# Weight splits and residual loads reordered at a hand-over between two matrix products

## The edit

ScalarE makes the high parts of weight tiles 4 and 5 ahead of the last tile's tap_gate, and those of activation tiles 4 and 5 after its silu. VectorE splits weight tiles 0 to 3 between the evacuations of the last up tile, and 4 and 5 ahead of its taps; before, 0 and 1 stood between the evacuations and 2 to 5 between and after the taps. The sync queue issues the eight loads of the residual XR (512 KB each) in one block ahead of d_load(8); before, they stood one by one beside d_load(12) to d_load(19). The u_loads 10 and 11 move into that block, and the u_loads from 12 on are issued one step further ahead of their weight tiles than before.

```diff
 (act_ff1)
             else:
-                for w in range(4):
+                for w in range(6):
                     d_high(w)
-                    u_high(w)
+                    if w < 4:
+                        u_high(w)
             tap_gate(PLAIN + n)
-        d_high(4)
-        u_high(4)
         tap_value(NFF - 1)
-        d_high(5)
-        u_high(5)
         silu(NFF - 1)
...
-            if 6 <= w < 22:
+            if 4 <= w < 22:
                 u_high(w)
 (dve_ff1)
             if more:
                 s_sums(n + 1)
+            else:
+                d_low(0)
             shared_end(n)
             if more:
                 s_lows(n + 1, 0, 1)
+            else:
+                d_low(1)
+                d_low(2)
             gate_end(n)
             if more:
                 s_lows(n + 1, 2)
             else:
-                d_low(0)
+                d_low(3)
             value(n)
             if more:
                 s_lows(n + 1, 3)
-            else:
-                d_low(1)
         value_end(NQ - 1)
+        for w in range(4, 6):
+            d_low(w)
         taps(0, NFF - 1)
-        d_low(2)
-        d_low(3)
         taps(1, NFF - 1)
-        d_low(4)
         gated(NFF - 1)
-        d_low(5)
 (sp_ff1)
         d_load(7)
         spill(NFF - 1)
         u_load(8)
-        d_load(8)
         u_load(9)
-        for w in range(9, 88):
+        for n in range(NT):
+            q.wait_ge(S.prd1, 7 * NQ)
+            q.dma(self.XR[:, n, :], self.io["s_x1"][n, :, :]).then_inc(S.dxr, 16)
+            if n in (1, 3):
+                u_load(10 + n // 2)
+        for w in range(8, 88):
             d_load(w)
-            if w < 21:
-                u_load(w + 1)
-            if 12 <= w < 20:
-                q.wait_ge(S.prd1, 7 * NQ)
-                q.dma(self.XR[:, w - 12, :], self.io["s_x1"][w - 12, :, :]).then_inc(S.dxr, 16)
+            if 8 <= w < 18:
+                u_load(w + 4)
             if 29 <= w < 51:
                 u_load(w - 7)
```

## What the kernel has to compute

```python
h2 = rms_norm(x, norm2_g[l])
up = h2 @ w_up[l].astype(h2.dtype)                # 1024 -> 2 x 2816
up = causal_depthwise_conv(up, ffn_dw_w[l])       # width 3
gate, val = jnp.split(up, 2, axis=-1)
x = x + (jax.nn.silu(gate) * val) @ w_down[l].astype(up.dtype)   # 2816 -> 1024
```

## Baseline

| | us |
|---|---|
| median of 3 runs | 2821.41 (2820.09 to 2825.44) |
| profiled execution | 2820.09 |
| its span | 2818.3 |
| TensorE (PE) busy | 2757.9 (98%) |
| VectorE (DVE) busy | 1682.3 (60%) |
| ScalarE (ACT) busy | 1107.9 (39%) |
| GpSimd (POOL) busy | 536.6 (19%) |

### One profiled run, no edit

How to read it: one execution, slowest core, us unless ns; L and a number is a source line. 1 busy time by engine, 2 the same in 40 slices (tenths; PEclk the granted TensorE clock), 3 DMA queues, 4 the chain that set the end, 5 groups by cost and what they waited for, 6 DMA issues and landing times.

```text
span 2818.3 us, 32003 instructions
## 1 busy us (share of the span) xinstructions
PE 2757.9 (98%) x12631; PEld 2236.1 (79%) x12631; DVE 1682.3 (60%) x2143; ACT 1107.9 (39%) x1548; POOL 536.6 (19%) x459
## 2 busy tenths in 40 slices
PE   9999999999999999999999999999999999999998
PEld 7877668788888788888878888666787888888887
DVE  6776554689999743333334444666638776775244
ACT  4312542343333443221236565655345222224332
POOL 1223111000110342111002223123422000004431
PEclk9999999999999999999999999999999999999999
DMA  3225532434444564345523322665642222225553
GB/s 122 83 74 147 143 76 101 141 100 125 129 125 122 170 219 131 122 144 170 195 82 97 106 73 81 202 181 164 215 162 105 83 90 77 82 81 191 168 165 105
DMA packets 131973, 362.59 MB, mean 129 GB/s; under 512 B 17384, under 2 KB 22120, under 8 KB 131824
## 3 DMA queue, kind: packets, MB, share of 16 engines
q1 hardware_dynamic: 111856, 304.21, 33.8%
q0 software_dynamic: 19968, 56.34, 6.9%
HBM read 280.62 MB, written 79.86 MB: 128 GB/s over the span
## 4 chain that ended last, share of the span: by engine, by line
PE 80%; DVE 10%; ACT 4%; issue 3%; DMA 2%; POOL 1%; SPq 0%; DVEq 0%; POOLq 0%; ACTq 0%
PE ps L215 79%; DVE cacc L186 1%; ACT PB L180 1%; PE ps L218 1%; DVE cv L186 1%; POOL ga L183 1%; DVE PB L186 1%; DVE tl L183 0%; DVE YA L183 0%; DMA raw<-in_w_win 0%; DVE ub L183 0%; DMA pwr<-in_w_up 0%; DVE AL L186 0%; DVE stk L183 0%; DVE sqacc L183 0%
## 5 line engine op out<-in xcount | busy, mean ns | idle before, releaser
L215 PE MATMUL ps<-AH,wh 128*128 128x512 f32 (+1 forms) x1104 | 445.9, 404 | 18.7 <-DVE T L183 5.7
L215 PE MATMUL ps<-AH,wl 128*128 128x512 f32 (+1 forms) x1104 | 431.6, 391 | 0.0
L215 PE MATMUL ps<-AL,wh 128*128 128x512 f32 (+1 forms) x1104 | 431.1, 390 | 0.0
L215 PEld LDWEIGHTS ps<-AH,wh 128*128 128x128 f32 (+1 forms) x1104 | 206.4, 187 | 73.0 <-issue 12.3
L215 PE MATMUL ps<-stk,stk 128*128 128x512 f32 (+3 forms) x832 | 242.3, 406 | 11.8 <-DVE small L195 5.9
L215 PEld LDWEIGHTS ps<-AH,wl 128*128 128x128 f32 (+1 forms) x1104 | 206.2, 187 | 46.6
L215 PEld LDWEIGHTS ps<-AL,wh 128*128 128x128 f32 (+1 forms) x1104 | 206.6, 187 | 44.3 <-issue 2.9
L215 PEld LDWEIGHTS ps<-stk,stk 128*128 128x128 f32 x832 | 146.7, 190 | 80.1 <-issue 32.6
L215 PE MATMUL ps<-euh,ewt 128*128 128x512 f32 x640 | 198.9, 391 | 4.1 <-DVE ewt L183 4.1
L183 DVE TENSOR_TENSOR wl<-raw,wh 128x1024 fp32r<-128x1024 f32 (+1 forms) x76 | 112.8, 1485 | 150.8 <-ACT wh L180 135.6
L180 ACT ACTIVATE wh<-raw 128x1024 fp32r<-128x1024 f32 (+3 forms) x123 | 120.8, 983 | 116.5 <-PE ps L215 103.3
(11 more groups left out here) (314 smaller groups left out, 6141.3 us busy)
## 6 DMA issues: line engine op xcount, KB each, us to landing
ewr<-in_dn SPq DMA_DIRECT2D x88, 256.0 KB, 3.1
dwr<-in_dn SPq DMA_DIRECT2D x88, 256.0 KB, 2.9
pwr<-in_w_up SPq DMA_DIRECT2D x38, 512.0 KB, 4.2
swr<-in_w_gu SPq DMA_DIRECT2D x38, 512.0 KB, 3.7
raw<-in_w_w2in SPq DMA_DIRECT2D x32, 512.0 KB, 4.3
scr_u<-cv SPq DMA_DIRECT2D x22, 512.0 KB, 2.6
eur<-scr_u SPq DMA_DIRECT2D x44, 256.0 KB, 3.4
scr_u<-uu SPq DMA_DIRECT2D x22, 512.0 KB, 5.0
```

The lines of the kernel that those rows point to most:

```text
L215: return Issued(self, self.e.matmul(out, l, r, start=start, stop=stop))
```

## Measured

Run time went up by 0.98%.

The changed kernel takes 2850.56 us (median of 4 runs, 2846.18 to 2852.07) against 2821.57 us: ratio 1.0098, 95% interval 1.0081 to 1.0115. It is slower by 29.0 us, outside the predicted range. The profiled execution took 2849.58 us, its span is 2847.8 us, 29.5 more than before.

What follows compares the result with a forecast made beforehand. TensorE was taken as the limit, with at most 5.5 us to win. Instead, about 8 us at tile 8, first slip included, plus another low-clock restart summed to about 9 us net: 2830 us, range 2821 to 2835.

Steps and rivals of the forecast that it cites:

- the two waits it described: TensorE waiting in the down product: about 4.9 us in step 0, and tile 8 starting about 8 us later than before.
- The step that failed: Down product's steps behind tile 8: the prediction gave them no term; its last was tile 8, about 8 us later.
- The last evacuation: Step 0's fourth matmul group waits about 4.9 us for VectorE's final subtraction, delayed by early splits to near 956.
- The residual loads ahead of load 8: Sync queue: about 6 MB up to load 8, 16 us at 397 GB/s; tile 8 split near 985, about 8 us later.
- the first slip: Step 0 of the down product: the wait for the last evacuation, about 4.9 us, 0.8 more than before.
- The other side: If loads overtake each other and VectorE keeps up, both waits vanish: 5.5 us won, 2816 us; chance of faster 0.10.

## Review

### Why the prediction was wrong

The prediction said 2830 us, 9 us slower; it is 29 us slower. The direction was right, and the two waits it described are there. It priced the change up to step 8 of the down product and missed the larger part, 15.9 of the 29 us, which comes behind it.

- **The step that failed: it costed nothing behind tile 8.** The sum has no term for the steps after it, as if the sync queue sent the weight loads after load 8 as fast as the buffers came free. They do not go out so. For w from 8 to 17 the change issues activation load w + 4 behind weight load w, where w + 1 stood: a lead of four steps in place of one. An activation load u first waits until u - 3 activation copies are done, so load w + 4 needs copy w, where load w + 1 needed copy w - 3. ScalarE makes that copy right behind its copy of weight tile w, which must have landed. So weight load w + 1, behind it in the same queue, cannot be issued before weight load w has made its whole round trip. With one weight load in flight, a step took 4.5 us against 2.72 us of matmuls. That is the main cause. With only this lead put back to one step, the changed kernel took 2834.62 us instead of 2850.56, and TensorE's waits of steps 9 to 18 (14.6 us) vanished. The lead of four alone, put into the kernel before, made it 2853.84 us, 32 us slower.
- **How it was missed.** The description of the change says that the activation loads are issued "one step further ahead". That is a misreading: from one step ahead they go to four, three further. The prediction has no word on the wait inside u_load, against which this lead runs.
- **The last evacuation.** Predicted: VectorE, now splitting early, finishes it late, and TensorE waits about 4.9 us in step 0 where it waited 4.1. Measured: 5.79 us. The mechanism was right, and the wait a little larger. What made it larger was not tested; one candidate is in VectorE's timeline after the change, where a split takes longer while GpSimd works. Here are one split without GpSimd and one within a busy stretch of GpSimd, then that stretch:

```profile
944.70 0.69 DVE L183 TENSOR_TENSOR ewt<-ewr,ewt 128x512 fp32r<-128x512 f32 x1 [4.50 <-ACT ewt L180]
...
952.24 1.75 DVE L183 TENSOR_TENSOR ewt<-ewr,ewt 128x512 fp32r<-128x512 f32 x1
```

```profile
949.51 3.93 POOL L183 TENSOR_TENSOR eul<-eur,euh 128x512 fp32r<-128x512 f32 x2
```

  The Trainium skill, "SBUF — State Buffer", section on the two separate sides, calls the port pair that VectorE and GpSimd share an exclusive lock: of a VectorE instruction with two inputs in SBUF, the on-chip memory, and a GpSimd instruction that reads there, the one that starts first holds the pair for its whole length and blocks the other. The trace fits: 1.75 us where GpSimd ran, 0.69 us where it did not; no run here took GpSimd's work away to test it. With the new split order alone the kernel took 2823.5 us, ratio 1.0004 (0.9994 to 1.0013), so the order is worth less than 4 us, and 0.8 us, as predicted, is within that.
- **The residual loads ahead of load 8.** Predicted: about 6 MB in the queue, 16 us at 397 GB/s (they are 15), tile 8 split near 985, and TensorE some 8 us later there than before, the first slip included. The mechanism was right: with the changed order, the split of tile 8 starts at 984.62 and TensorE waits 7.69 us. That 7.69 is so near to 8 is in part luck, as the 8 us were the whole delay of tile 8 and not this wait alone. Step 0 began 1.4 us earlier in this trace (948.02 against 949.45). Counted from there, tile 8 started some 11 us later than before (986.60 - 948.02 against 977 - 949.45). TensorE also started 2.0 us after the split had, when GpSimd's low part of the activation tile was ready, for which the prediction has no term:

```profile
984.62 0.69 DVE L183 TENSOR_TENSOR ewt<-ewr,ewt 128x512 fp32r<-128x512 f32 x1 [14.60 <-ACT ewt L180]
985.19 1.26 POOL L183 TENSOR_TENSOR eul<-eur,euh 128x512 fp32r<-128x512 f32 x1 [14.01 <-ACT euh L180]
```

  So the net was mis-sized too: with all of the change but the lead of four, the kernel is 12.8 us slower than before, not 9. In the trace of that kernel, whose span is 16.6 us longer, TensorE waits 8.3 + 5.7 - 4.1 = 9.9 us more and is busy 5.6 us more (2763.5 against 2757.9); step 0 also began 1.2 us later. The busy time grew at a granted clock of 0.78 from 960 to 970 and 0.74 from 990 to 1000, against 0.87 and 1.00 before.
- **The other side.** The prediction's way to a gain of 5.5 us was that the loads overtake each other and VectorE keeps up. Neither happened: load 8 reached ScalarE 10.5 us after its issue (973.45 to 983.94), where a weight load alone in the queue took 3.06, and TensorE waited 5.79 us for VectorE in step 0.

### What to carry to other kernels

A queue in program order is only as deep as its tightest wait: before moving a load ahead, work out which event its wait needs, and whether that event depends on the load just ahead of it in the same queue. If it does, a ring of buffers behaves as one, as the nine did here, and the step costs a whole round trip (4.5 us). The signs in this profile were idle transfers (108 GB/s, with DMA engines that moved 397 before) and a short wait of TensorE in every step. Bulk loads that are needed late belong behind the loads that are needed next: eight of 512 KB and three of 256 KB, put ahead of one weight tile, cost 11 us.

### What was not expected of the hardware

Idle time of TensorE came with lower granted clocks behind it, by an amount that the sum of waits does not show. In the kernel before with only the activation loads issued four steps ahead, 20.6 us of added waits came with 13.5 us of slower matmuls: with waits of up to 3.3 us in single steps the clock averaged 0.67 from 1010 to 1020, and one step took 5.46 us instead of 2.72. In the changed kernel, with nine waits of 0.33 to 1.94 us, one a step, the clock stayed at 1.00 from 990 to 1030. It was 0.66 from 980 to 990, with the wait of 7.69 us, and 0.63 from 1033 to 1036, behind a tenth wait of only 1.83 us. So the length of the last wait alone does not decide it, and what does was not tried.
